# Hybrid attention and convolution layer: attention blocks interleaved with projection and feed-forward blocks, down weights streamed

**Profiler page.** How to read it: one execution, slowest core, us unless ns; L and a number is a source line. 1 busy time by engine, 2 the same in 40 slices (tenths; PEclk the granted TensorE clock), 3 DMA queues, 4 the chain that set the end, 5 groups by cost and what they waited for, 6 DMA issues and landing times.

```text
span 3684.2 us, 53787 instructions; the slowest of 8 cores (3652.3 to 3684.2 us)
## 1 busy us (share of the span) xinstructions
PE 3248.4 (88%) x18215; PEld 1537.9 (42%) x18560; DVE 1657.3 (45%) x2291; ACT 1095.9 (30%) x1354; POOL 1587.3 (43%) x1060
## 2 busy tenths in 40 slices
PE   5996787887887777399999999999999999999997
PEld 2443443443443333144444444444444444444443
DVE  1222675655658676334343343343343434334332
ACT  0112566665656554211111111112111111111110
POOL 1443663433468786324424433433442442443332
PEclk8998998998989898699999999999999999999999
DMA  8557558855655543543334324324324333432421
GB/s 147 124 143 150 139 144 182 191 153 155 170 127 147 127 118 77 143 142 141 123 104 155 119 99 155 126 92 166 120 93 159 132 121 114 153 122 98 160 101 65
DMA packets 309849, 488.03 MB, mean 132 GB/s; under 512 B 168432, under 2 KB 229872, under 8 KB 302320
## 3 DMA queue, kind: packets, MB, share of 16 engines
q1 hardware_dynamic: 291568, 396.45, 34.4%
q0 software_dynamic: 18016, 88.12, 11.7%
HBM read 440.49 MB, written 110.10 MB: 149 GB/s over the span
## 4 chain that ended last, share of the span: by engine, by line
PE 68%; DMA 9%; ACT 6%; issue 6%; POOL 6%; DVE 4%; SPq 1%; DVEq 0%; ACTq 0%; POOLq 0%
PE ps L772 30%; PE ps L783 16%; PE ps L670 7%; PE ps L750 6%; PE ps L723 3%; PE ps L667 3%; DMA qs<-a_st 2%; PE ps L697 2%; DMA a_win<-wgu 2%; ACT a_rec L839 2%; ACT a_rec L838 1%; ACT a_PT L823 1%; POOL a_ct L1126 1%; POOL a_PT L1138 1%; DMA ks<-a_st 1%
## 5 line engine op out<-in xcount | busy, mean ns | idle before, releaser
L670 PE MATMUL ps<-a_xT,a_win 128*128 128x512 bf16 (+1 forms) x2704 | 668.3, 389 | 122.3 <-DVE a_st L974 38.8
L772 PE MATMUL ps<-c_x1T,a_win 128*128 128x512 bf16 x2767 | 628.6, 381 | 22.4 <-ACT c_x1T L864 10.2
L772 PE MATMUL ps<-c_x1T,c_wr 128*128 128x512 bf16 x2766 | 623.6, 379 | 19.2 <-ACT c_x1T L864 10.1
L1061 DVE TENSOR_TENSOR c_hT<-ps,c_sg 128x512 bf16<-128x512 f32 x352 | 243.5, 692 | 878.0 <-PE ps L772 878.0
L1138 POOL TENSOR_TENSOR a_PT<-a_PT,a_et 128x1024 bf16<-128x1024 bf16 x192 | 418.2, 2183 | 462.5 <-ACT a_PT L823 462.3
L872 ACT ACTIVATE c_sg<-ps 128x512 f32<-128x512 f32 x352 | 210.2, 597 | 1124.0 <-PE ps L772 1124.0
L823 ACT ACTIVATE a_PT<-ps 128x1024 bf16<-128x1024 f32 x384 | 390.1, 1024 | 321.4 <-PE ps L697 320.6
L1162 POOL TENSOR_TENSOR c_sc<-c_sc,c_mhalf 128x1 f32<-128x1 f32 x128 | 78.4, 613 | 838.5 <-DVE c_sc L886 837.8
L670 PEld LDWEIGHTS ps<-a_xT,a_win 128*128 128x128 bf16 x2816 | 260.3, 101 | 423.9 <-issue 196.8
L772 PEld LDWEIGHTS ps<-c_x1T,a_win 128*128 128x128 bf16 x2816 | 274.9, 98 | 354.5 <-issue 30.0
L772 PEld LDWEIGHTS ps<-c_x1T,c_wr 128*128 128x128 bf16 x2816 | 274.0, 98 | 347.4 <-issue 20.6
(11 more groups left out here) (80 smaller groups left out, 3270.3 us busy)
## 6 DMA issues: line engine op xcount, KB each, us to landing
a_win<-wgu SPq DMA_DIRECT2D x176, 512.0 KB, 3.6
c_wr<-wgu SPq DMA_DIRECT2D x176, 512.0 KB, 3.6
c_x<-xo SPq DMA_DIRECT2D x64, 512.0 KB, 8.0
yo<-c_ob POOLq DMA_DIRECT2D x64, 512.0 KB, 3.0
a_Vt<-vs SPq DMA_DIRECT2D x128, 240.0 KB, 4.2
a_xT<-xt POOLq DMA_DIRECT2D x28, 1024.0 KB, 11.1
a_Vt<-vs SPq DMA_DIRECT2D x128, 192.0 KB, 4.2
qs<-a_st SPq DMA_DIRECT2D x128, 128.0 KB, 3.5
```

What stands on the lines that cost most here:

```text
L670: mm = e.matmul(bank(b)[:, 0:nt], lhsT=win[:, cb, k, j * 128:(j + 1) * 128], rhs=xs[:, k, lo:lo + nt], start=k == 0, stop=k == 7, skip_gro ...
L772: mm = e.matmul(pp[u % 4][:, g, :], lhsT=wr[gi % 4][:, g, k, :], rhs=x1T[:, k, :], start=k == 0, stop=k == 7)
L1061: e.tensor_tensor(out=hT[:, f, :], in0=pp[u % 4][:, 1, :], in1=sg[f % 2][:], op=ALU.mult).then_inc(s_hT, 1)
```

**Starting point.**

- time, median of 3: 3688.66 us (3687.48 to 3947.13)
- profiled execution: its time, its span on the slowest core: 3685.86 us, 3684.2 us
- spans of the 8 cores: 3652.3 to 3684.2 us
- granted clock of TensorE, mean per core: 0.951 to 0.956
- busy share: PE, DVE, POOL, ACT: 88%, 45%, 43%, 30%
- PE busy, tenths in 40 slices of 92 us: 5996787887787777399999999999999999999997
- moved by DMA: 488.03 MB, mean 132 GB/s
- last projection or attention matmul; first gate matmul: 1474 us; 1552 us
- chain that ended last: PE, DMA, ACT: 68%, 9%, 6%

**Task.**

```python
# D_MODEL 1024, 8 heads of 64, D_FF 2816, ALPHA = 2**0.25, ATTN_CONFIGS = ((128,1),(512,4),(2048,16))
def _dilated_band_attention(q, k, v, window, dilation, slopes):
    ...
    s = jnp.einsum('bdnqhc,bdnkhc->bdnhqk', qs, kb, preferred_element_type=jnp.float32) * (1.0 / math.sqrt(Dh))
    ...
    bias = -slopes[None, :, None, None] * dist[:, None]
    s = jnp.where(valid[:, None], s + bias, NEG)
    m = jnp.max(s, axis=-1, keepdims=True)
    p = jnp.exp(s - m)
    den = jnp.sum(p, axis=-1, keepdims=True)
    lse = (m + jnp.log(den))[..., 0]
    o = jnp.einsum('bdnhqk,bdnkhc->bdnqhc', p / den, vb.astype(jnp.float32))
    ...

def _layer(x, w_in, conv_w, g_attn, g_conv, w_o, ln1_g, ln1_b, w_gate, w_up, w_down, ln2_g, ln2_b):
    p = x @ w_in                                   # q, k, v, u, gate_b, gate_c, 512 columns each
    ...
    attn = _mixed_dilated_attention(q, k, v).reshape(B, S, A)   # three configs, weights softmax(lse)
    conv = _short_conv(u, gate_b, gate_c, conv_w)  # gate_b * conv3(gate_c * u)
    mix = jnp.concatenate([_rmsnorm(attn, g_attn), _rmsnorm(conv, g_conv)], axis=-1) @ w_o
    x = _layernorm(ALPHA * x + mix, ln1_g, ln1_b)
    ffn = (jax.nn.silu(x @ w_gate) * (x @ w_up)) @ w_down
    x = _layernorm(ALPHA * x + ffn, ln2_g, ln2_b)
    return x
```

**Change tried.** One plan (`Plan`) replaces the two. The projection goes over each tile once (20 tiles), 0.56 of an attention slot per product; attention slots that are left go on in the feed-forward blocks, one for each gate and up step and 11 in the down part, until the 16 units are done. A unit takes 28 slots, 24 of them with scores. Attention keeps four PSUM banks, one pair for scores and one for values, and the rest of the kernel shares the other four. Every table product is made by VectorE. Keys and queries have one buffer each; the rings of staging, exps and values are one shorter each. The down weights are cast to bf16 in HBM during the projection and streamed in every block through 11 buffers, with the down matmuls in two halves of 512 columns, for four token tiles at once. The gate and up ring has three buffers. Layer norms work in place on a ring of eight x tiles. The `...` lines leave out renamings and bookkeeping.

```diff
-NXT, NST, NPT, NV, NYST = 3, 6, 5, 4, 3
+NXT, NST, NPT, NV, NYST = 3, 5, 4, 3, 3
 NB = NOWN // 512
-NX1, NX2 = 7, 3
-RATE = 1.425
-
-XSEQ = [(0, n) for n in range(2, 10)] + [(1, n) for n in range(12)] + [(1, n) for n in range(2, 10)]
+NX, NWR = 8, 3
+NOUT, NIN = 14, 8
+RATE1, RATE2 = 0.56, 0.5
+FFN_BANKS = (4, 5, 6, 7)
+
+XSEQ = [(0, n) for n in range(2, 10)] + [(1, n) for n in (1, 2, 0, 3, 10, 4, 11, 5, 6, 7, 8, 9)]
 UNITS = [(c, h, hp) for c in range(2) for h in range(2) for hp in range(4)]
...
+
+
+    def take(self, *key):
+        b = FFN_BANKS[self.nbank % 4]
+        self.nbank += 1
+        self.bank_of[key], self.held[key] = b, self.bank_user.get(b)
+        self.bank_user[b] = key
...
 
+
+    def ready(self):
+        return self.ui < len(UNITS) and UNITS[self.ui][0] * 2 + UNITS[self.ui][1] < self.avail
+
+    def slot(self):
+        tl, ui, k = self.tl, self.ui, self.k
+        for _ in range(2):
+            if self.norms:
+                tl.append(self.norms.pop(0))
+                if tl[-1][0] == "ats" and tl[-1][2] == 3:
+                    self.stored += 1
+        if not self.ready():
+            return
+        if k % 2 and k >= 5:
+            tl.append(("acc", 12 * ui + (k - 5) // 2))
+        if k < 24:
+            tl.append(("S", 24 * ui + k))
+        if 1 <= k <= 24:
+            tl.append(("exp", 24 * ui + k - 1))
+        if 2 <= k <= 25:
+            tl.append(("mul", 24 * ui + k - 2))
+        if k % 2 == 0 and k >= 4:
+            tl.append(("pv", 24 * ui + k - 4))
+            tl.append(("pv", 24 * ui + k - 3))
+        if k % 2 == 0 and k <= 20:
+            tl.append(("vl", 12 * ui + k // 2 + 1))
+        if ui + 1 < len(UNITS):
+            if k == 24:
+                self.next_kq = ui + 1
+            if k == 26:
+                tl.append(("et", ui + 1))
+        if k == 27:
+            self.norms += [("nA", ui, 0), ("nA", ui, 1), ("nD", ui, 0), ("nD", ui, 1), ("ats", ui, 0), ("ats", ui, 1),
+                           ("nA", ui, 2), ("nA", ui, 3), ("nD", ui, 2), ("nD", ui, 3), ("ats", ui, 2), ("ats", ui, 3)]
+            self.ui, self.k = ui + 1, 0
+        else:
+            self.k = k + 1
+
+    def pump(self, rate):
+        self.load_next()
+        if self.hold:
+            self.hold -= 1
+        elif self.ready() or self.norms:
+            self.credit = min(self.credit + rate, 2.0)
+            if self.credit >= 1.0:
+                self.credit -= 1.0
+                self.slot()
+
+    next_kq, hold = 0, 0
+
+    def load_next(self):
+
+        if self.next_kq is not None:
+            c, h, hp = UNITS[self.next_kq]
+            if c * 2 + h < self.avail:
+                self.tl.append(("kq", self.next_kq))
...
     def product(self, kind, c, n, j, i):
-        b = self.banks[self.nbank % len(self.banks)]
-        self.nbank += 1
         p = len(self.prods)
-        self.prods.append((kind, c, n, j, i, b))
+        self.take("prod", p)
+        self.prods.append((kind, c, n, j, i))
         self.tl.append(("mm", p, 0))
         if kind not in ("gcE", "uE"):
-            self.pump()
+            self.pump(RATE1 / 2)
         self.tl.append(("mm", p, 1))
         self.tick()
...
+    def down(self, tb, half):
+        tl = self.tl
+        for tt in range(4):
+            self.take("dn", tb, half, tt)
+        for f in range(0, NOUT, 2):
+            tl.append(("dnf", tb, half, f))
+            tl.append(("wdl", tb * 22 + half * 11 + f // 2 + 11))
+            self.pump(RATE2)
+            self.tick()
+        for tt in range(4):
+            tl.append(("dnt", tb, half, tt))
+            self.defer(1, "dz", tb, half, tt)
+            if tt == 3:
+                for f in range(NOUT, NF, 2):
+                    tl.append(("wdl", tb * 22 + half * 11 + f // 2 + 11))
+            self.pump(RATE2)
+            self.tick()
+            if half:
+                self.defer(1, "st2", tb, tt)
+                self.defer(3, "ap2", tb, tt)
+                self.defer(4, "out", tb, tt)
+
...
+                        self.a_load(tb + 1)
+                        for tt in range(4):
+                            tl.append(("xl2", tb + 1, tt))
+                    if f == 4:
+                        tl.append(("sq", tb + 1))
+                    if f == 6:
+                        self.ssq(tb + 1)
+                    if f in (8, 11, 14, 17):
+                        self.mix_late(tb + 1, (f - 8) // 3)
+                self.take("g", tb, f)
+                self.take("u", tb, f)
+                tl.append(("gate", tb, f))
+                self.pump(RATE2)
+                tl.append(("up", tb, f))
+                tl.append(("wl", tb * NF + f + NWR))
+                self.pump(RATE2)
+                tl.append(("hm", tb, f))
+                self.tick()
+            self.down(tb, 0)
+            if nxt:
+                for tt in range(4):
+                    self.tr(tb + 1, tt)
+            self.down(tb, 1)
+        while self.late:
+            self.tick()
+        assert self.ui == len(UNITS) and not self.norms
 
...
                 elif t[0] == "S":
                     g = t[1]
                     ui, blk, di, m = attn_block(g // 2)
-                    lp, sp = ui % 2, g % 2
-                    w.wait_ge(s_k[lp], 16 * (ui // 2 + 1))
-                    w.wait_ge(s_q[lp][1 if di else 0], 16 * (ui // 2 + 1))
-                    if g < 2:
-                        product_free(w, P1.holder.get(2 * sp))
-                        product_free(w, P1.holder.get(2 * sp + 1))
-                    else:
-                        w.wait_ge(s_exp, g - 1)
+                    w.wait_ge(s_k, 16 * (ui + 1))
+                    w.wait_ge(s_q[1 if di else 0], 16 * (ui + 1))
+                    if g:
...
                     for u in range(2):
                         for k0, d, ch, nch, o0, N, vj, c0, first, last in attn_tiles(2 * g + u):
                             for h2 in range(2):
                                 rows = slice(64 * h2, 64 * h2 + 64)
-                                out = pp[sp][:, h2, u * 256 + o0:u * 256 + o0 + N]
+                                out = pp[0][:, h2, u * 256 + o0:u * 256 + o0 + N]
...
                     mm.then_inc(s_trm, 1)
...
                     tb, f = t[1:]
                     gi = tb * NF + f
-                    u = P2.pair["gu", tb, f]
-                    w.wait_ge(s_wr[gi % 4], 16 * (gi // 4 + 1))
...
-                        mm.then_inc(s, 1)
-                elif t[0] == "dn":
-                    tb, tt, half, part = t[1:]
-                    u = P2.pair["dn", tb, tt]
-                    hsl = slice(half * 512, (half + 1) * 512)
-                    if part == 0 and half == 0:
-                        pair_free(w, u)
-                    for f in range(11 * part, 11 * part + 11):
-                        w.wait_ge(s_hT, tb * NF + f + 1)
-                        w.wait_ge(s_wd[0 if f < 12 else f // 2 - 5], 16)
-                        mm = e.matmul(pp[u % 4][:, half, :], lhsT=hT[:, f, tt * 128:(tt + 1) * 128], rhs=wd(f, hsl), start=f == 0, stop=f == NF - 1)
-                    if part == 1:
-                        mm.then_inc(s_dmm, 1)
+                    key, g, s_done = ("g", 0, s_g) if t[0] == "gate" else ("u", 1, s_u)
+                    w.wait_ge(s_wr[gi % NWR], 16 * (gi // NWR + 1))
+                    w.wait_ge(s_tr, 4 * (tb + 1))
+                    bank_free(w, (key, tb, f))
+                    for k in range(8):
+                        mm = e.matmul(bank_of(key, tb, f), lhsT=wr[gi % NWR][:, g, k, :], rhs=x1T[:, k, :], start=k == 0, stop=k == 7)
+                    mm.then_inc(s_done, 1)
+                elif t[0] == "dnf":
+                    tb, half, f0 = t[1:]
+                    q = tb * 22 + half * 11 + f0 // 2
+                    w.wait_ge(s_wd[q % 11], 16 * (q // 11 + 1))
+                    w.wait_ge(s_hT, tb * NF + f0 + 2)
+                    for fi in range(2):
+                        for tt in range(4):
+                            if f0 + fi == 0:
+                                bank_free(w, ("dn", tb, half, tt))
+                            mm = e.matmul(bank_of("dn", tb, half, tt), lhsT=hT[:, f0 + fi, tt * 128:(tt + 1) * 128], rhs=wd[q % 11][:, fi, :], start=f0 + fi == 0, stop=False, skip_group_check=True)
+                    mm.then_inc(s_dnf, 1)
+                elif t[0] == "dnt":
+                    tb, half, tt = t[1:]
+                    w.wait_ge(s_hT, tb * NF + NF)
+                    for f in range(NOUT, NF):
+                        q = tb * 22 + half * 11 + f // 2
+                        w.wait_ge(s_wd[q % 11], 16 * (q // 11 + 1))
+                        mm = e.matmul(bank_of("dn", tb, half, tt), lhsT=hT[:, f, tt * 128:(tt + 1) * 128], rhs=wd[q % 11][:, f % 2, :], start=False, stop=f == NF - 1, skip_group_check=True)
...
-                    e.activation(out=PT[g % NPT][:], in_=pp[g % 2][:], func=AF.Exp, scale=0.125).then_inc(s_exp, 1)
```

(212 more changed lines are left out.)

723 lines of the change are left out of this document (273 added, 450 removed).

**Effect.** New time over old: 1.223, so slower.

The changed kernel took 4514.11 us (median) against 3688.66 us of the kernel before: ratio 1.223, 95% interval 1.220 to 1.227. The ratios and the times of the experiments are of executions in which the cores of both dies had about the same granted clock; in one of the changed kernel, of 4652.85 us, the cores of one die had 0.86 instead of 0.90. The profiled execution took 4517.31 us, with a span of 4515.8 us on its slowest core. The granted clock of TensorE fell from 0.951 to 0.956 per core to 0.894 to 0.899.

A forecast was written before the change was run, and what follows sets the result against it. TensorE was taken to bound the second stage (99% busy), not the first. Projection to 930 us, change of stages 30, blocks 2132 plus 276 for moved attention gave 3370 us; 80 of new waits made 3450 us, range 3330 to 3620.

The forecast's parts named there:

- the change of stages: Between the projection's end and the feed-forward blocks: taken to cost some 30 us.
- the last term: The 16 feed-forward blocks: 2132 us as before, 276 us for 11 attention units, 80 us of new waits.
- what ScalarE does in a step: Gate and up step, if each switch loads a table: 1.02 + 0.60 + 2.57 = 4.2 us, against TensorE's 4.7 us.
- 8 us of waits per block: Ten blocks: scores, with one pair of banks, wait for casts, sums and norms on ScalarE; 80 us in all.
- The rival named beside the forecast: TensorE waits for both table loads in 220 gate and up steps, 565 us; about 3930 us; slower by over 2%: 0.11.
- in the shadow of the products: In the blocks: streamed down weights, like VectorE's additional 192 table products of 1.37 us, were to stay hidden.
- The block term: The 16 blocks: 2132 us as before, plus 276 us of attention units and 80 us of new waits.
- 276 us for the attention moved there: In the blocks: 11 attention units of 25 us each added to the blocks' 2132 us.
- the 80 us allowed: In the blocks with attention: new waits of 8 us for each of ten blocks.
- The share of busy time: In the projection, after the first group is ready: TensorE taken as busy at a share of 0.87.
- its remaining work: Projection after about 270 us: 248 products, 450 us, and five attention units, 125 us; 660 us at the busy share.
- TensorE's attention work per step: In the gate and up steps: 1.05 us of attention beside 16 matmuls of 0.227 us.

**Why the prediction was wrong.**

Forecast were 3450 us and a faster kernel; measured were 4514 us and a slower one. The forecast summed 930 us to the end of the projection, 30 us for the change of stages and 2488 us for the 16 blocks; measured were 1081, 114 and 3320 us. The 832 us by which the last term was exceeded decide.

**The main cause is the place of the attention slot in the order of a gate and up step, together with the table switches between exp and silu.** The slot fell behind the up product. There exp stands in ScalarE's order after a silu that waits for the gate product issued after the scores, so between two scores stand in line the gate product, a table load of 1.28 us, silu of 0.60 us, another load of 1.28 us and exp of 1.02 us: 6.8 us from scores to scores, 2.78 us of it TensorE idle. This came back in most gate and up steps with scores, 537 us in 168 waits in the blocks. With the slot moved between gate and up, and as many table loads, that wait fell to 116 us and the kernel took 4036 us. With the slot left and silu replaced by exp, so that no table is loaded, it fell to 91 us and the kernel took 4010 us.

**The failed step: load instead of line.** The forecast summed what ScalarE does in a step, 4.2 us, found it below TensorE's 4.7 us, and allowed 8 us of waits per block. Both sums were about right: silu, two loads and exp took 4.2 us, and TensorE's work 5.0 us at the lower clock that it got (16 products of 0.247 us, 1389.7 us by 5632, and 1.04 us of attention). But scores have a single pair of banks, so each waits for the exp of the one before, and what counts is the line from scores to exp in ScalarE's order, with the waits of the instructions that stand in it. The forecast left that wait out, as if the gate product were done by then, which holds only if the slot stands before the up product. The plan gives two chances of half a slot per step, and by its code a remainder from the projection decides on which of them it falls; the trace has it on the second. The rival named beside the forecast, waits for both table loads in each step, 3930 us, had the right engine; but that its 2.57 us per step are close to the 2.78 us measured is luck: with as many loads the wait all but went when the slot was moved. It also left out the other wait and the clock.

**A wait in the queue that was not seen.** At the second gate and up step of each block the sync queue takes up the loads of the next block's x tiles. They need the tiles that the block before still has in its last layer norm, and the gate and up weights stand behind them: 22 us of idle TensorE in a block without attention, 200 us in all. The forecast held the streamed down weights to be in the shadow of the products, and did not follow the order of the queue in which the gate and up weights stand. With the x loads issued later, this wait fell to 14 us and the kernel took 4415 us, 100 us less; a part lay beneath the other wait, and 54 us came back as a wait for squares that GpSimd makes behind the same layer norms.

**The clock, not priced.** The block term took TensorE's work at the rate of before. The granted clock was 0.89 in the blocks with attention and 0.92 in the rest, where the blocks of before had 0.99 (there TensorE was busy 97% of the time, 2067 of 2132 us, and not the 99% that the forecast took). In one stretch of 40 us in gate and up steps, with 12 us of scores' waits, the granted clock was 0.86, so not at the upper of its two levels throughout; in 40 us of a down part, with 2 us of waits, it was 1.00, the upper level. TensorE's busy time in the blocks was 2519 us instead of 2067 us and 276 us for the attention moved there, 176 us more; as 244 scores stood in the blocks and not 264, and attention took 257 us there, the slower work is some 195 us. Put together, 457 us of scores' waits beyond the 80 us allowed, 200 us for weights and 176 us of work beyond the forecast make 833 us, the excess of the block term. With the slot moved and the x loads issued later, both at once, the clock was 0.96 and 0.95 and the kernel took 3851 to 3861 us: some 660 us given back, where the two moves one by one gave 478 and 100 us.

**The projection's end, mis-sized.** The share of busy time was well guessed (0.86 measured, 0.87 assumed) and its remaining work took 699 us instead of 660 us. But scores could start at 381 us and not at 270 us: the 960 matmuls of 120 products were done only at some 295 us (977 in the first 300 us), products done are not keys stored and loaded, and the trace of before already had its first scores at 342 us. The change of stages took 114 us instead of 30 us, 73 us of it scores that wait for exp: slots stand between mix and transposes, and exp behind casts that wait for GpSimd.

**What was right.** TensorE's attention work per step, the first gate matmul well before the old one (1195 instead of 1552 us), and VectorE's table products in the shadow: the values waited for them for 0.3 us. Made by VectorE alone in the kernel before, with nothing else changed, they brought it to 3622.72 us, ratio 0.979 (0.977 to 0.982).

**What stays open.** With the slot moved, the x loads later and silu replaced by exp, the kernel took 3785 us, 87 us above the one before. The first gate matmul is then still some 360 us earlier, so the blocks cost some 450 us more than in the kernel before. Of these, by the windows of that run, TensorE's attention work is 241 us; its idle time is 218 us instead of 65 us, made of several small waits (the largest 77 us for squares by GpSimd and 43 us of scores for exp); and its other work took some 60 us more, at a clock of 0.97 and 0.95. No run took this rest apart further, and none put the second pair of score banks back. Whether a plan with an earlier end of the projection would beat the kernel before was not tried.

**What to carry to other kernels.**

Where work of one chain is woven into another, don't compare busy sums per step: write down, in each engine's order, what stands between an instruction and the one that frees its buffer, with the waits of the instructions in between, and look which place in the step keeps that line shorter than the work beside it. Functions of two table sets that alternate on ScalarE put two loads into that line; the Trainium skill, "ScalarE: Activation LUTs", section "Table sets: the hidden batching unit", says to batch calls by set, and the trace agrees: 4514 us with 346 loads of 1283 ns between silu and exp, 4010 us without them. Where the loads stood beside products they cost less: 66 us, from 3851 to 3785 us. Follow the queue of a DMA issuer the same way: a load that waits for a store holds back every load behind it, here by 22 us a block.

**What the runs showed of the hardware that was not expected.**

- The table load does not run ahead of the wait of its function. Before 170 of the 181 silu loads ScalarE was idle, 814 us in all, until a gate product was done; in one step read from the trace it was idle for 2.58 us, and only then came the load of 1.28 us and silu.
- TensorE's granted clock was lower where short waits came back step after step: 0.89 over the blocks in which it was idle for some 2.8 us in most gate and up steps, 0.96 with most of these waits gone, 0.99 in the blocks of before, 97% busy.
- VectorE's product of exps and table took 1365 ns with GpSimd making every other one of them, and 764 ns with VectorE making all in the same kernel. The Trainium skill, "SBUF — State Buffer", section "SBUF: two separate sides", says that VectorE and GpSimd share a pair of ports of which one at a time has exclusive use, where a VectorE operation has two inputs in SBUF and the GpSimd one reads SBUF; the two times agree with that, but no run here shows the ports themselves.
